# An expert stage whose row gather is issued one group of blocks ahead, with GpSimd's waits for scatters behind it and the next rows' transposes ahead of a down product

## The diff under test

GpSimd: `scatter` is split into `scatter(i, hf)` (issue the two indirect DMAs of one half) and `reopen(i, hf)` (wait until they have landed, raise `yb_open`). The gather of quad 1 is issued ahead of the loop. In the loop, quad i issues the scatters of half 0 and then the gather of quad i + 2, and only then waits for the scatters' landing. The last two quads stand behind the loop and each issues both halves' scatters before it waits. The index tile `sidx` has four columns, two for each half, and `quads_i` a second element, the number of the last quad but one. In `gather` the wait for `tr_full` comes ahead of the copy of the indices.

PE: `turn_rows(i + 1)` moves ahead of `down(i, 0)`. DVE: `turned(i + 1)` moves ahead of `result(i, 0)`. ACT's and SP's programs stay as they are.

```diff
--- before.py
+++ after.py
@@ -187,7 +187,7 @@
         rs = sb("rs", [12, 3, N_GRP])
         r1 = sb("r1", [12, 3])
         slot_i = sb("slot_i", [3, 2], I32)
-        quads_i = sb("quads_i", [1], I32)
+        quads_i = sb("quads_i", [2], I32)
         slot_pages = sb("slot_pages", [DEC_B * PAGES], I32)
         SCR = 21184
         scratch = sb("scratch", [SCR])
@@ -219,7 +219,7 @@
                   ("tmp", 4 * TOK, "kdm"), ("lngb", 2048, "o"))
         M = carve(("xg", D), ("xgT", KD * P), ("sg", D_FF), ("hid", D_FF), ("hidT", 2 * KF * HALF_ROWS), ("y", 2 * D_FF),
                   ("tab", MAX_QUADS * 4), ("tabq", 4 * MAX_QUADS * 4), ("pln", PLN_W), ("ptmp", MAX_CHUNKS * 8), ("ch", 3 * N_EXP),
-                  ("sidx", 2), ("gidx", 1), ("done", N_EXP), ("experts", MAX_QUADS), ("yy", 3 * 2 * D),
+                  ("sidx", 4), ("gidx", 1), ("done", N_EXP), ("experts", MAX_QUADS), ("yy", 3 * 2 * D),
                   ("lngb", 2048))
 
         def gcol(name):
@@ -636,40 +636,43 @@
 
             def gather(i):
 
+                counted(pool, Q["tr_full"], i)
                 pool.tensor_copy(gidx, tab[:, bass.ds(i, 1), 0]).then_inc(Q["gidx_set"], 1)
                 counted(pool, Q["gidx_set"], i)
-                counted(pool, Q["tr_full"], i)
                 pool.indirect_dma_start(out=xg, out_offset=None, in_=x_rows[l],
                                         in_offset=bass.IndirectOffsetOnAxis(ap=gidx, axis=0)).then_inc(Q["xg_in"], 16)
 
-            def scatter(i):
-
-                pool.tensor_copy(sidx, tabq[:, 0:2, bass.ds(i, 1), 1]).then_inc(Q["sidx_set"], 1)
-                counted(pool, Q["sidx_set"], i * 2 + 1)
-                counted(pool, Q["yd_done0"], i + 2)
+            def scatter(i, hf):
+
+                pool.tensor_copy(sidx[:, 2 * hf:2 * hf + 2], tabq[:, 2 * hf:2 * hf + 2, bass.ds(i, 1), 1]).then_inc(Q["sidx_set"], 1)
+                counted(pool, Q["sidx_set"], i * 2 + (hf + 1))
+                counted(pool, Q[f"yd_done{hf}"], i + 2)
                 for a2 in range(2):
                     pool.indirect_dma_start(
-                        out=y_quarters[l], out_offset=bass.IndirectOffsetOnAxis(ap=sidx[:, a2:a2 + 1], axis=0),
-                        in_=yb[:, 0, a2, :], in_offset=None, bounds_check=8 * TOK - 1, oob_is_err=False).then_inc(Q["y_out0"], 16)
-                counted(pool, Q["y_out0"], i * 32 + 32)
-                pool.sem_inc(Q["yb_open0"], 1)
-                pool.tensor_copy(sidx, tabq[:, 2:4, bass.ds(i, 1), 1]).then_inc(Q["sidx_set"], 1)
-                counted(pool, Q["sidx_set"], i * 2 + 2)
-                counted(pool, Q["yd_done1"], i + 2)
-                for a2 in range(2):
-                    pool.indirect_dma_start(
-                        out=y_quarters[l], out_offset=bass.IndirectOffsetOnAxis(ap=sidx[:, a2:a2 + 1], axis=0),
-                        in_=yb[:, 1, a2, :], in_offset=None, bounds_check=8 * TOK - 1, oob_is_err=False).then_inc(Q["y_out1"], 16)
-                counted(pool, Q["y_out1"], i * 32 + 32)
-                pool.sem_inc(Q["yb_open1"], 1)
+                        out=y_quarters[l], out_offset=bass.IndirectOffsetOnAxis(ap=sidx[:, 2 * hf + a2:2 * hf + a2 + 1], axis=0),
+                        in_=yb[:, hf, a2, :], in_offset=None, bounds_check=8 * TOK - 1, oob_is_err=False).then_inc(Q[f"y_out{hf}"], 16)
+
+            def reopen(i, hf):
+
+                counted(pool, Q[f"y_out{hf}"], i * 32 + 32)
+                pool.sem_inc(Q[f"yb_open{hf}"], 1)
 
             pool.sem_inc(Q["yb_open0"], 1)
             pool.sem_inc(Q["yb_open1"], 1)
-            last = last_quad(pool, l)
-            with pool.Fori(0, last) as i:
-                gather(i + 1)
-                scatter(i)
-            scatter(last)
+            pool.wait_ge(S["plan_ready"], l + 1)
+            before_last = pool.value_load(quads_i[0:1, 1:2], min_val=2 * TOK // P - 2, max_val=MAX_QUADS - 2)
+            gather(1)
+            with pool.Fori(0, before_last) as i:
+                scatter(i, 0)
+                gather(i + 2)
+                reopen(i, 0)
+                scatter(i, 1)
+                reopen(i, 1)
+            for i in (before_last, before_last + 1):
+                for hf in range(2):
+                    scatter(i, hf)
+                for hf in range(2):
+                    reopen(i, hf)
 
         @block.gpsimd
         def _(pool):
@@ -1201,7 +1204,8 @@
             some = pt[:, 0:MAX_QUADS]
             link(dve.tensor_scalar(some, pcol("quads"), end_ch[:, N_EXP - 1:N_EXP], None, ALU.is_lt))
             link(dve.tensor_reduce(r1[:, 11, 1:2], some, X, ALU.add))
-            dve.tensor_scalar(quads_i[:, :], r1[:, 11, 1:2], -1.0, None, ALU.add).then_inc(S["plan_ready"], 1)
+            dve.tensor_scalar(quads_i[:, 1:2], r1[:, 11, 1:2], -2.0, None, ALU.add)
+            dve.tensor_scalar(quads_i[:, 0:1], r1[:, 11, 1:2], -1.0, None, ALU.add).then_inc(S["plan_ready"], 1)
 
             def turned(i):
                 dve.wait_ge(Q["tr_full"], i + 1)
@@ -1227,8 +1231,8 @@
             hidden(0, 0)
             with dve.Fori(0, last) as i:
                 hidden(i, 1)
+                turned(i + 1)
                 result(i, 0)
-                turned(i + 1)
                 hidden(i + 1, 0)
                 result(i, 1)
             hidden(last, 1)
@@ -1607,8 +1611,8 @@
             with pe.Fori(0, last) as i:
                 six = experts_of(i)
                 gate_up(i, 1, six[2:4])
+                turn_rows(i + 1)
                 down(i, 0, six[0:2])
-                turn_rows(i + 1)
                 turn_hidden(i, 1)
                 gate_up(i + 1, 0, six[4:6])
                 down(i, 1, six[2:4])
```

## The computation

```python
for l in range(DEPTH):                                  # DEPTH = 2
    mix = _diff_conv_mixer(...) if l % 2 == 0 else _retention_mixer(...)
    x = _layer_norm(DN_ALPHA * x + mix, ln_g[l, 0], ln_b[l, 0])
    x = _layer_norm(DN_ALPHA * x + _moe(x, w_router, b_router, w_e_gate[l], w_e_up[l], w_e_down[l]),
                    ln_g[l, 1], ln_b[l, 1])

def _moe(x, w_router, b_router, wg, wu, wd):            # 16 experts, D_FF = 512
    ...                                                 # best group of 4 experts, top 2 in it
    for e in range(N_EXPERTS):
        hid = jax.nn.silu(xt @ wg[e]) * (xt @ wu[e])
        y = y + gates[:, e:e + 1] * (hid @ wd[e])
```

## Where the time went without the edit

| | us |
|---|---|
| median of 3 runs | 1482.84 |
| lowest and highest run | 1480.04, 1492.35 |
| the profiled execution | 1478.08 |
| its span, first to last instruction | 1476.2 |

### Profiler output for the unedited kernel

How to read it: one execution, slowest core, us unless ns; L and a number is a source line. 1 busy time by engine, 2 the same in 40 slices (tenths; PEclk the granted TensorE clock), 3 DMA queues, 4 the chain that set the end, 5 groups by cost and what they waited for, 6 DMA issues and landing times.

```text
span 1476.2 us, 21318 instructions
## 1 busy us (share of the span) xinstructions
PE 1083.2 (73%) x8508; PEld 609.3 (41%) x8509; DVE 413.3 (28%) x847; ACT 152.2 (10%) x313; POOL 236.1 (16%) x356
## 2 busy tenths in 40 slices
PE   5994667735677676729999999998992654677670
PEld 4533443423344444415454554644442332444440
DVE  0598443520011010052332433324134000001005
ACT  1103232100000000011101111011000000000000
POOL 1393100030111111100202111020002010111110
PEclk9996667758788888859999999998995788788885
DMA  9502350628998859671563626544033697985863
GB/s 344 208 0 87 114 240 32 252 83 344 418 422 335 345 220 363 247 244 57 184 211 133 205 95 213 185 149 178 26 141 147 243 407 299 419 346 224 356 252 109
DMA packets 81195, 327.70 MB, mean 222 GB/s; under 512 B 7107, under 2 KB 16415, under 8 KB 72805
## 3 DMA queue, kind: packets, MB, share of 16 engines
q1 hardware_dynamic: 59469, 259.70, 45.1%
q0 software_dynamic: 16048, 50.69, 10.2%
q10 hardware_dynamic: 5616, 16.42, 3.2%
HBM read 297.20 MB, written 32.59 MB: 223 GB/s over the span
## 4 chain that ended last, share of the span: by engine, by line
PE 55%; DMA 22%; DVE 13%; issue 5%; POOL 3%; ACT 2%; SPq 1%; POOLq 0%; ACTq 0%; DVEq 0%
PE ps L1647 11%; PE ps L1569 11%; DMA scratch<-x_rows,scratch 8%; DMA ring<-in_w_e_up_dram 7%; DVE scratch L1304 5%; PE ps L1594 4%; DMA y_quarters<-scratch 4%; PE ps L1966 4%; PE ps L1866 4%; PE ps L1893 3%; PE ps L1685 2%; PE ps L1879 2%; PE ps L1831 2%; PE ps L1551 2%; DMA ring<-in_w_in_a_dram 1%
## 5 line engine op out<-in xcount | busy, mean ns | idle before, releaser
L1569 PE MATMUL ps<-ring,scratch 128*32 128x256 f32 x3840 | 262.6, 438 | 105.7 <-DMA ring<-in_w_e_up_dram 76.8
L1569 PEld LDWEIGHTS ps<-ring,scratch 128*32 128x32 f32 x3840 | 154.8, 126 | 204.3 <-issue 158.2
L1647 PE MATMUL ps<-xT,ring 128*128 128x320 f32 x640 | 186.6, 453 | 3.7 <-DMA ring<-in_w_in_a_dram 2.9
L1647 PEld LDWEIGHTS ps<-xT,ring 128*128 128x128 f32 x640 | 126.5, 200 | 65.0 <-issue 20.1
L1594 PE MATMUL ps<-ring,scratch 128*32 128x256 f32 x1920 | 115.2, 388 | 18.5 <-issue 9.2
L1213 DVE TENSOR_TENSOR scratch<-scratch,ps 64x512 f32<-64x512 f32 x30 | 20.6, 685 | 379.8 <-ACT scratch L834 379.8
L1551 PE MATMUL ps<-gen_sb,scratch 128*128 128x128 f32 x120 | 26.3, 389 | 109.0 <-DMA scratch<-x_rows,scratch 109.0
L1594 PEld LDWEIGHTS ps<-ring,scratch 128*32 128x32 f32 x1920 | 66.4, 112 | 61.5 <-issue 17.6
L1462 DVE SCALAR_TENSOR_TENSOR scratch<-scratch,ps 128x512 f32<-128x512 f32 x64 | 43.9, 687 | 137.7 <-PE ps L1893 130.6
L1304 DVE SCALAR_TENSOR_TENSOR scratch<-scratch 128x256 f32<-128x256 f32 x120 | 75.6, 707 | 0.0
L1551 PEld LDWEIGHTS ps<-gen_sb,scratch 128*128 128x128 f32 x120 | 21.1, 213 | 115.2 <-DMA scratch<-x_rows,scratch 114.0
(11 more groups left out here) (299 smaller groups left out, 1059.8 us busy)
## 6 DMA issues: line engine op xcount, KB each, us to landing
ring<-in_w_e_gate_dram SPq DMA_DIRECT2D x32, 2048.0 KB, 12.3
ring<-in_w_e_up_dram SPq DMA_DIRECT2D x32, 2048.0 KB, 16.5
ring<-in_w_e_down_dram SPq DMA_DIRECT2D x32, 2048.0 KB, 15.5
scratch<-in_state_ret_dram POOLq DMA_DIRECT2D x32, 512.0 KB, 5.9
ring<-in_w_in_c_dram SPq DMA_DIRECT2D x8, 2048.0 KB, 13.7
out_ret_sample_dram<-scratch POOLq DMA_DIRECT2D x32, 512.0 KB, 4.3
ring<-in_w_in_a_dram SPq DMA_DIRECT2D x5, 2048.0 KB, 21.6
ring<-in_w_in_c_dram SPq DMA_DIRECT2D x8, 1024.0 KB, 12.4
```

The lines of the kernel that those rows point to most:

```text
L1569: ins = pe.matmul(ps[r0:r0 + CHUNK, B_GU + hf, a2 * 256:a2 * 256 + 256], xgT[:, k, c0:c0 + CHUNK], ring[:, slot + j, k * D_FF + n * 256:k ...
L1647: ins = pe.matmul(bank(j)[:, 0:TOK], w[:, k, k0:k0 + P], xT[:, k, :], start=k == 0, stop=k == KD - 1)
```

## Expected

PE's loop waits for gathers (68 us reachable) were taken as the bound, then weight loads. Gains of 34 and 23 make 57 us: 1478.08 becomes 1421, plus 4.8 to the median gives 1426 us, range 1407 to 1460.

## On the chip

Faster: a run takes 3.4% less time than it did.

| | before | after |
|---|---|---|
| median, us | 1481.44 (4 runs, 1475.49 to 1492.35) | 1432.01 (4 runs, 1430.51 to 1433.45) |
| ratio to before, 95% interval | | 0.9658 (0.96 to 0.9716) |
| span of the profiled execution | 1476.2 | 1428.3 |

What follows compares the result with a forecast made beforehand.

Steps and rivals of the forecast that it cites:

- The gather, a quad ahead: Expert stages' loops: gather waits gone, 68 us, with 27 us of clock; 95 us if nothing else were late.
- Transposes ahead of the down product: PE and DVE order in each quad: 13 quads by 0.4 us gained, 13 by 1.2 us lost; put at zero.
- Waits behind the gather: GpSimd's chain of a quad: 22.5 us, below 25.5, so the moved landing waits count for nothing.
- What is late next, the weights: Expert stages: weight loads bind next, leaving a gain of 34 us in layer 0 and 23 in layer 1.
- The mixers keep their lengths: Sign expected in the new profile, outside the expert stages: the mixers take as long as before.
- Gather behind the scatters: Rival, chance 0.13: gather carried out after two scatters of its queue, landing in 18.6 us; gain 24, total 1459 us.
- Weights at 359 GB/s: Rival, chance 0.06: expert weights load at that rate throughout; gain 9 in layer 0, 15 in layer 1, total 1459 us.
- PE as the bound: Rival, chance 0.05: weights keep up in the expert stages, so all 95 us go, total 1388 us.
- Slower by a late gather: Rival, chance 0.04: late gather holds back down product and SP's queue; at 24 us, ten quads lose 30 us, 1513.

Runs made afterwards that it cites:

- e1: Changed kernel with PE and DVE back in the old order, so only GpSimd's new program remains: 1432.83 us, ratio 0.9626.
- e4: Kernel before, with each expert weight load of the expert stage moving only half its matrix: 1363.84 us.
- e2: Kernel before with only PE's and DVE's order changed (transposes and copies ahead of down product and result of half 0): 1498.51 us, ratio 1.0087.
- e3: Changed kernel, but in the loop GpSimd waits for the landing of half 0's scatters before issuing the gather: 1418.4 us, ratio 0.9579.
- e5: Changed kernel, with each expert weight load of the expert stage moving only half its matrix: 1300.03 us.
- e9: Changed kernel run and profiled once more, nothing altered: 1424.25 us.
- e6: Changed kernel with one VectorE instruction put in ahead of layer 0's last norm: 1419.32 us.
- e10: Changed kernel with three VectorE instructions put in ahead of layer 0's last norm: 1421.1 us.
- e8: Kernel before run and profiled once more, nothing altered: 1484.2 us.
- e11: Changed kernel, but in the loop the gather is issued behind the scatters of half 1: 1436.78 us, ratio 0.9683.

## Looking back

### Why the prediction was right

**The gather, a quad ahead: right.** All ten loop waits are gone, 68 us. Issue at 5.2 us behind the down product (5.8 said), landing within 12.6 us of the 13.6 that I had (in the quad shown PE wanted the rows 15.9 us behind the issue). e1 shows it alone carries the result. What I left out is that the loads themselves had drawn out the landings: with half of them the kernel before waited 35.2 us for gathers in its loops instead of 68 (e4).

**Transposes ahead of the down product: right as a zero in this kernel** (e1: 0 to 4 us gained), and by itself a loss of 18 us in the stages (e2).

**Waits behind the gather: right as nothing** (e3). Even a gather that waits for the scatters' landing comes in time.

**What is late next, the weights: right in kind and size.** For layer 0 I put the weights of expert 15 at 545 to 564 us; its products began at 558.18 behind a wait of 6.50 us, and the stage ended at 596.1, gain 33.5 of 34 said. Layer 1 gained 24.1 of 23. The rate in two stretches:

```profile
328.00:440.00 112.00, 74.26 (x1104) 45.02 (x1100) 9.64 (x14) 7.63 (x15) 11.13 (x16) 0.83 0.93 381
440.00:560.00 120.00, 96.29 (x1604) 60.16 (x1599) 13.78 (x20) 10.18 (x20) 24.13 (x35) 0.97 0.97 401
```

381 GB/s, then 401, are 391 over the whole, close to my lower bound of 386. The waits for gate and up weights grew by 25.3 us in layer 0, 16 of them at experts 7, 10, 14 and 15 as said. In layer 1 the count had two flaws. It let the loads end at expert 14, but the last pair with expert 14 began with no wait (1353.14), the waits ahead of it being for expert 13 (4.09 us); and 1291 plus 77, 84 and 90 us gives 1368, 1375 and 1381, not 1370, 1377 and 1383. Counted from the stage's start that pair still began 25.1 us sooner than before, and only 1.6 of it had been gained by quad 3, as I had it. Both sizes were chosen from ranges of about 20 us (26 to 45, 15 to 36): that each came out within 1.1 us is luck. e5 shows that the loads are the limit.

**"The mixers keep their lengths": wrong.** This step failed. In the profiled pair the mixer stage was 9.8 us longer, and it ate a sixth of the gain. It is not a property of the change: e9, the same kernel, has 510.6, and there the median was 1424.25 against 1481.66 for the kernel before beside it, 57 us. I had treated the executions' spread (1480 to 1492) as something to add to the median, and not asked in which stage it lies; in the profiles it lies there, as stretches of lower clock.

**The rivals.** Gather behind the scatters: the slowest landing is 12.6 us (12.7 in e9), not 18.6; the medians, 11.5 and 11.2 in two profiles of the changed kernel and 10.9 and 11.2 in two of the kernel before, show no cost clear of their spread. Weights at 359 GB/s: the slices exclude it. PE as the bound: nearly so with half the loads, where the products of expert 15 began at 506.97 us (about 510 said). Slower by a late gather: seen in e2, 18 us in the stages, where the gather is late; in the changed kernel it is not.

No version beat the changed kernel beyond the mixer stage's own spread: e3, e6, e9 and e10 lie between 1418 and 1424 us with the same expert stages within 1.5 us.

### What to carry to other kernels

A wait removed from a chain is worth its length only down to the next resource: sum the bytes that must move between two fixed points at the measured rate, and take the later of the two ends. Two kinds of wait that stand in for one another do not add: here 35 us of gather waits cost 16, while the waits for weights fell by 23. And before a difference of one per cent is explained, cut both timelines at stages: a stage that the change does not touch but that moved is a measurement of the spread, and a second profile of the same kernel tells it for the price of one run.

### What the runs showed of the hardware that I had not expected

The same PE instructions of the mixer stage took 445.4 us of PE time in e8 and 459.4 in the changed kernel's first profile, since stretches at 1.2 GHz come or stay away while PE is busy without a gap; between two profiles of the changed kernel that is 13.7 us of 1430. An indirect gather of 512 KB lands in 4.2 to 4.9 us ahead of the stage's weight loads. Beside full-rate loads it took up to 12.7, with a median of 10.7 to 11.7 in eight profiles, but of 7.5, 7.9 and 9.1 in e1, e3 and e11; beside half loads (e4) the median was 6.3 and the longest 8.7.
